# Four instead of three of eight chunk pairs by seven block products, eight slots for split weights, and the first loop pass written out

**Trace summary.** How to read it: one execution, slowest core, us unless ns; L and a number is a source line. 1 busy time by engine, 2 the same in 40 slices (tenths; PEclk the granted TensorE clock), 3 DMA queues, 4 the chain that set the end, 5 groups by cost and what they waited for, 6 DMA issues and landing times.

```text
span 1167.8 us, 16352 instructions
## 1 busy us (share of the span) xinstructions
PE 1154.0 (99%) x5648; PEld 975.7 (84%) x5648; DVE 904.3 (77%) x1215; ACT 616.5 (53%) x790; POOL 137.4 (12%) x86
## 2 busy tenths in 40 slices
PE   9999999999999999999999999999999999999996
PEld 8889989988888788888888888888888888888886
DVE  6489767767777988887878787888878787857674
ACT  6544465466465654645555454546354554547552
POOL 0222443436024100000000000000000000000111
PEclk9999999999999999999999999999999999999998
DMA  9655555454654565564646564655646464484541
GB/s 344 211 180 181 180 181 169 159 179 145 213 168 163 186 243 180 195 214 166 224 167 224 174 218 156 239 178 198 216 161 230 165 228 168 147 304 163 195 165 72
DMA packets 113116, 223.33 MB, mean 191 GB/s; under 512 B 5193, under 2 KB 6417, under 8 KB 112816
## 3 DMA queue, kind: packets, MB, share of 16 engines
q1 hardware_dynamic: 112608, 222.08, 56.3%
q10 hardware_dynamic: 464, 0.66, 0.2%
HBM read 220.63 MB, written 2.10 MB: 191 GB/s over the span
## 4 chain that ended last, share of the span: by engine, by line
PE 91%; DVE 3%; issue 2%; ACT 2%; POOL 1%; DMA 1%; SPq 0%; DVEq 0%; POOLq 0%; ACTq 0%
PE ps L1408 13%; PE ps L1410 13%; PE ps L1409 13%; PE ps L1611 12%; PE ps L1613 12%; PE ps L1612 12%; PE ps L1442 3%; PE ps L1441 3%; PE ps L1440 3%; PE ps L1450 1%; DMA arena<-in_p 1%; DVE w_lo L955 1%; ACT w_hi L664 1%; PE ps L1606 1%; PE ps L1604 1%
## 5 line engine op out<-in xcount | busy, mean ns | idle before, releaser
L664 ACT ACTIVATE w_hi<-w_raw 128x1024 fp32r<-128x1024 f32 x306 | 324.0, 1060 | 357.3 <-PE ps L1410 180.0
L955 DVE TENSOR_TENSOR w_lo<-w_raw,w_hi 128x1024 fp32r<-128x1024 f32 x270 | 339.2, 1261 | 210.7 <-ACT w_hi L664 208.9
L1611 PE MATMUL ps<-w_hi,nT_hi 128*128 128x512 f32 x350 | 137.1, 392 | 0.0
L1613 PE MATMUL ps<-w_hi,nT_lo 128*128 128x512 f32 x350 | 136.3, 389 | 0.0
L1612 PE MATMUL ps<-w_lo,nT_hi 128*128 128x512 f32 x350 | 136.2, 389 | 0.0
L1408 PE MATMUL ps<-w_hi,oT_hi 128*128 128x512 f32 x320 | 125.8, 393 | 0.0
L1410 PE MATMUL ps<-w_hi,oT_lo 128*128 128x512 f32 x320 | 124.6, 390 | 0.0
L1409 PE MATMUL ps<-w_lo,oT_hi 128*128 128x512 f32 x320 | 124.5, 389 | 0.0
L1408 PE MATMUL ps<-w_hi,nT_hi 128*128 128x512 f32 x280 | 111.4, 398 | 0.0
L1410 PE MATMUL ps<-w_hi,nT_lo 128*128 128x512 f32 x280 | 109.1, 390 | 0.0
L1409 PE MATMUL ps<-w_lo,nT_hi 128*128 128x512 f32 x280 | 109.0, 389 | 0.0
(11 more groups left out here) (240 smaller groups left out, 2283.6 us busy)
## 6 DMA issues: line engine op xcount, KB each, us to landing
w_raw<-in_w_gate SPq DMA_DIRECT2D x88, 512.0 KB, 3.9
w_raw<-in_w_up SPq DMA_DIRECT2D x88, 512.0 KB, 4.7
w_raw<-in_w_down SPq DMA_DIRECT2D x44, 1024.0 KB, 5.0
w_raw<-in_w_in SPq DMA_DIRECT2D x32, 1024.0 KB, 5.1
w_raw<-in_w_out SPq DMA_DIRECT2D x16, 1024.0 KB, 5.0
w_raw<-in_w_pgate SPq DMA_DIRECT2D x16, 1024.0 KB, 5.0
w_raw<-in_w_in SPq DMA_DIRECT2D x14, 512.0 KB, 9.6
w_raw<-in_w_ple SPq DMA_DIRECT2D x2, 1024.0 KB, 5.9
```

The costliest lines, as they stand in the source:

```text
L664: nc.scalar.activation(tiles_of(m)[0], source_of(m), ACT.Copy).then_inc(hi_ready, 1)
L955: nc.vector.tensor_tensor(lo, source_of(m), hi.bitcast(F32), ALU.subtract).then_inc(lo_ready, 1)
L1611: nc.tensor.matmul(bank[:, :], x[0], w[0], start=first, stop=False)
L1613: return nc.tensor.matmul(bank[:, :], x[1], w[0], start=False, stop=last)
```

**Old kernel.**

| | before |
|---|---|
| median time | 1170.06 us (3 runs, 1169.43 to 1171.83) |
| time of the profiled execution | 1169.63 us |
| span of the profiled execution | 1167.8 us |
| granted TensorE clock, mean | 0.997 |
| TensorE matmul busy | 1154.0 us (99%), 5648 instructions |
| TensorE weight load busy | 975.7 us (84%) |
| VectorE busy | 904.3 us (77%) |
| ScalarE busy | 616.5 us (53%) |
| GpSimd busy | 137.4 us (12%) |
| HBM read, mean rate | 220.63 MB, 191 GB/s |
| TensorE's share of the chain that ended last | 91% |

**Reference program.**

```python
a = rmsnorm(h, g_mix[i]);  z = a @ w_in[i]             # 2048 x 5120
# dilated attention on q, k, v and a causal width-31 convolution on cv, cg
h = h + jnp.concatenate([o_attn, o_conv], axis=-1) @ w_out[i]
f = rmsnorm(h, g_ffn[i])
h = h + (jax.nn.silu(f @ w_gate[i]) * (f @ w_up[i])) @ w_down[i]   # 2048 x 5632, twice; 5632 x 2048
gte = jax.nn.sigmoid(rmsnorm(h, g_ple[i]) @ w_pgate[i] + b_pgate[i])
h = h + (p[i] @ w_ple[i]) * gte
return rmsnorm(h, g_final)
```

**Patch.** The kinds of the eight chunk pairs become `PPSSPSSP`: pairs 2, 3, 5 and 6 take seven products (before: 2, 4 and 6). A panel has 32 units instead of 30. The loop's ring has eight slots, two of them in a new tensor. The first of the ten passes is written out ahead of the loop on TensorE, VectorE, ScalarE and the DMA queue. At the entry to it, the swish and product of the first panel stand ahead of the last activation part and the last weight split, and the copy of the transposed result stands between the new splits. The transposes of the small inputs stand two units later. The DMA scratch of the build is set to 2048.

```diff
@@ -61,7 +61,7 @@
 VALUE_COLUMN, GATE_COLUMN = IN_COLUMN["cv"], IN_COLUMN["cg"]
 X_TURN_AT = {1: 2, 2: 5, 3: 9}
 X_SPLIT_AT = {1: 0, 2: 5, 3: 9}
-SMALL_AT, RB_AT = 10, 15
+SMALL_AT, RB_AT = 12, 15
 WO_A = IN0 + 8 * len(IN_PANELS)
 WO_B = WO_A + 8
 WO_C = WO_B + 8
@@ -69,12 +69,12 @@
 LOOP0 = FFN0 + 16
 LOOPS = FP - 1
 QUADS = KC // 2
-QUAD_KINDS = "PPSPSPSP"
+QUAD_KINDS = "PPSSPSSP"
 QUAD_UNITS = [4 if kind == "S" else 2 for kind in QUAD_KINDS]
 QUAD_AT = [sum(QUAD_UNITS[:i]) for i in range(QUADS + 1)]
 DOWN_AT = QUAD_AT[QUADS]
 PER_LOOP = DOWN_AT + 8
-LOOP_SLOTS = 6
+LOOP_SLOTS = 8
 S_QUADS = [i for i in range(QUADS) if QUAD_KINDS[i] == "S"]
 S_FIRST, S_LAST = S_QUADS[0], S_QUADS[-1]
 PLE0 = LOOP0 + PER_LOOP * LOOPS
@@ -221,6 +221,7 @@
         ntop = sb("ntop", [P, HEADS, TT])
         den = sb("den", [P, HEADS, TT])
         rden = sb("rden", [P, HEADS, TT])
+        w_extra = sb("w_extra", [P, 2, 4, NP], F32R)
         sb("align", [P, 8])
         with nc.sbuf_tensor("arena", [P, 11504], F32) as arena:
             pass
@@ -326,9 +327,11 @@
             if in_loop(m):
                 n = (m - LOOP0) % LOOP_SLOTS
                 if n == 4:
-                    return tuple(o[:, 10:14].rearrange("p (k a) t -> p k (a t)", k=2) for o in (oT_hi, oT_lo))
+                    return tuple(o[:, 12:16].rearrange("p (k a) t -> p k (a t)", k=2) for o in (oT_hi, oT_lo))
                 if n == 5:
                     return w_more[:, 0:2], w_more[:, 2:4]
+                if n >= 6:
+                    return w_extra[:, n - 6, 0:2], w_extra[:, n - 6, 2:4]
                 return w_hi[:, n], w_lo[:, n]
             return w_hi[:, m % SLOTS], w_lo[:, m % SLOTS]
 
@@ -507,7 +510,8 @@
                         down_split(i, it)
                         load_quad(i, bass.ds(it * NP + 2 * NP, NP))
 
-            with sp.Fori(0, LOOPS - 1) as it:
+            feed_forward(0, False)
+            with sp.Fori(1, LOOPS - 1) as it:
                 feed_forward(it, False)
             feed_forward(LOOPS - 1, True)
             n = PLE0 // 2
@@ -864,6 +868,9 @@
 
             for m in range(IN0, LOOP0):
                 step(m)
+                if m == LOOP0 - 1:
+                    sc.wait_ge(rstd_ready, 3)
+                    swish_of(LOOP0)
                 for i in range(QUADS):
                     if m == A_AT[i]:
                         a_hi(i)
@@ -871,15 +878,15 @@
                     if m == S_AT[i]:
                         s_hi(n)
                 split_hi(m + AHEAD)
-            sc.wait_ge(rstd_ready, 3)
-            swish_of(LOOP0)
             for m in range(LOOP0 + SLOTS, LOOP0 + LOOP_SLOTS):
+                if m == LOOP0 + SLOTS + 2:
+                    act_hi(ACT_BANKS, 0)
                 split_hi(m)
 
-            def feed_forward(it, last):
+            def feed_forward(it, last, first=False):
 
                 for t in range(PER_LOOP):
-                    if t == 2:
+                    if t == 2 and not first:
                         act_hi(ACT_BANKS, it)
                     if t == QUAD_AT[S_LAST + 1]:
                         sc.wait_ge(half_done, LOOP0 + t + PER_LOOP * it)
@@ -897,7 +904,8 @@
                     elif t + LOOP_SLOTS - PER_LOOP < SLOTS:
                         split_hi(PLE0 + t + LOOP_SLOTS - PER_LOOP)
 
-            with sc.Fori(0, LOOPS - 1) as it:
+            feed_forward(0, False, True)
+            with sc.Fori(1, LOOPS - 1) as it:
                 feed_forward(it, False)
             feed_forward(LOOPS - 1, True)
             for m in range(PLE0, END):
@@ -1234,6 +1242,10 @@
                 for i in range(QUADS):
                     if m == NORMAL_AT[i]:
                         normalise(i)
+                if m == LOOP0 - 1:
+                    ve.wait_ge(panel_read, Q_DOWN)
+                    first_swiglu()
+                    split_lo(m + AHEAD)
                 for i in range(QUADS):
                     if m == A_AT[i]:
                         a_lo(i)
@@ -1244,17 +1256,17 @@
                     ahead = QUAD_AT[i] - LOOP_SLOTS
                     if ahead < 0 and m - LOOP0 in (ahead, ahead + 1):
                         weight_sums(m - LOOP0 - ahead, 0, i)
-                if not by_pool(m + AHEAD):
+                if not by_pool(m + AHEAD) and m < LOOP0 - 1:
                     split_lo(m + AHEAD)
-            ve.wait_ge(panel_read, Q_DOWN)
-            first_swiglu()
             for m in range(LOOP0 + SLOTS, LOOP0 + LOOP_SLOTS):
+                if m == LOOP0 + SLOTS + 2:
+                    act_lo(ACT_BANKS, 0)
                 split_lo(m)
 
-            def feed_forward(it, last):
+            def feed_forward(it, last, first=False):
 
                 for t in range(PER_LOOP):
-                    if t == 2:
+                    if t == 2 and not first:
                         act_lo(ACT_BANKS, it)
                     if t == QUAD_AT[S_LAST + 1] + 1:
                         ve.wait_ge(product_copied, 2 + 2 * it)
@@ -1293,7 +1305,8 @@
                         split_lo(PLE0 + t + LOOP_SLOTS - PER_LOOP)
                 add_down(3, it)
 
-            with ve.Fori(0, LOOPS - 1) as it:
+            feed_forward(0, False, True)
+            with ve.Fori(1, LOOPS - 1) as it:
                 feed_forward(it, False)
             feed_forward(LOOPS - 1, True)
 
@@ -1719,7 +1732,8 @@
                         rows = slice(2 * k, 2 * k + 2)
                         tokens_by_columns(LOOP0 + DOWN_AT + 2 * c + k, DOWN_BANKS[c], oT_hi[:, rows], oT_lo[:, rows], k == 0, k == 1, it)
 
-            with pe.Fori(0, LOOPS - 1) as it:
+            feed_forward(0)
+            with pe.Fori(1, LOOPS - 1) as it:
                 feed_forward(it)
             feed_forward(LOOPS - 1)
             for c in range(2):
@@ -1788,7 +1802,7 @@
     import concourse.bacc as bacc
     from concourse.bass_utils import run_bass_kernel_spmd
 
-    nc = bacc.Bacc("TRN2", target_bir_lowering=False, num_devices=1)
+    nc = bacc.Bacc("TRN2", target_bir_lowering=False, num_devices=1, dynamic_dma_scratch_size=2048)
     arrays, args = {}, []
     for name in _INS:
         a = np.ascontiguousarray(inputs[name])
```

**Predicted.** The prediction took TensorE, never waiting in the loop, to bound the kernel. Dropped matmuls 6.8, entry 1.2 and small inputs 0.3 sum to 8.3 us saved, so 1161.8 us, range 1159.3 to 1166.5.

**After the run.** About level: a run takes 0.23% less time than it did.

The changed kernel took 1168.45 us (median of 20 runs, 1167.90 to 1168.89), the kernel before 1171.28 us (20 runs beside them, 1169.43 to 1172.42). The ratio is 0.9977, 95% interval 0.9970 to 0.9984: faster by 2.8 us. The forecast was 8.3 us, and the time lies above its range (1166.5 at most). The profiled executions are 1.3 us apart in span, as that of before was a quick one for its kernel.

A forecast was written before the change was run, and what follows sets the result against it.

The forecast's parts named there:

- 30 removed matmuls at 0.227 us: On TensorE, three matmuls dropped in each of ten panels, 0.227 us apart, shorten the end directly by 6.8 us.
- VectorE at about 90%: In the loop, extra splits and sums add 4.5 us a panel of about 64, raising VectorE from 82%.
- the slots cover the deficit: At two adjacent S pairs, eight slots and surrounding P pairs cover 4 us: VectorE needs about 13.5, TensorE takes 9.5.
- the way to the other side: Lead gone at the S pairs: TensorE waits 4 us in each of ten panels, about 1202 us; chance of slower 0.07.
- the wait of 2.45 us ahead of the first transposes goes: At the entry, the SwiGLU product the transposes waited 2.45 us for now comes before 1.9 us of other work.
- a new one of about 1 us comes: At the entry, TensorE needs the second weight unit at 391.9 us and waits about 1 us for its late split.
- 1.2 us net: At the entry, the gain expected after setting the new wait against the old one removed.
- fourth set of activation sums: On GpSimd at the entry, it adds another 4 us after the third set's end at 385.3, ending at 389.3 us.
- ScalarE's half of that unit come late: At the entry, ScalarE, stopped behind GpSimd's activation sums, splits the second weight unit late; TensorE needs it at 391.9 us.
- The small inputs: Later transposes of the small inputs save a few tenths, booked as 0.3 us.

**Why the prediction was wrong.**

The direction was right and the size was not: 1161.8 us was forecast, 8.3 us less than before, and the changed kernel took 1168.45 us, 2.8 us less than before.

**The main cause: where the new tensor lies.** The step that failed: the forecast priced 30 removed matmuls at 0.227 us and took it that every other matmul keeps that pace. The count and the price hold: with the new tensor placed well, a loop pass took 63.47 us against 64.15 before, 0.68 less. But the 69 matmuls a pass that stream weights from the new slots took 396 ns instead of 389, 0.2335 us from start to start instead of 0.2267. The tensor starts 32 bytes past a multiple of 64 in each partition, and the stationary operands start at multiples of 64. Ten passes of 69 matmuls at 0.0068 us are 4.7 us; the whole pass was 0.55 us longer than in the aligned kernel, 64.02 against 63.47, as some of the first matmuls behind each such block are late too (0.230 to 0.236 us). Putting the 32-byte filler tensor `align`, which stood behind the new tensor, ahead of it, with no other edit, brought the kernel from 1168.45 to 1163.34 us. These 5.1 us are most of the 6.65 us by which the time lies above the forecast. TensorE's busy share could not show this: it was 100% of the same stretch in the kernel before, the changed one and the aligned one. What showed it were the matmuls in 100 us (451, 447, 451) and the groups kept apart by operand.

**VectorE and two S pairs in a row.** Forecast: VectorE at about 90%, the slots cover the deficit, and the way to the other side was a wait of 4 us in every pass. Measured: 88% in the stretch and not one wait in the later passes. With VectorE equally busy in the aligned kernel (88.35 of 100 us) the matmuls ran at 389 ns, so its traffic does not slow them. The Trainium skill says in "SBUF — State Buffer", section Terms, that TensorE and ScalarE have SBUF ports of their own, apart from the pair that VectorE shares with GpSimd; the aligned run agrees with it, as far as VectorE goes.

**The entry.** Forecast: the wait of 2.45 us ahead of the first transposes goes, a new one of about 1 us comes, 1.2 us net. The order of events on GpSimd was right, its fourth set of activation sums ending at 388.8 us (389.3 forecast), and so was the size, the second unit of weights coming 1.24 us late. The way was right only in part: the forecast had ScalarE's half of that unit come late, but ScalarE had it ready at 390.39 us (with VectorE's split of 1.2 us right behind it, that would have been some 0.15 us late, an estimate), and VectorE began its half at 391.42 us, held by the fourth set's split and by two sums of weights that eight slots instead of six put two units earlier. Two more waits were missed: 0.5 us for the first unit, whose split stood behind another of these weight sums (1.48 us), and 1.53 us in the first pass's down product, since VectorE carries its backlog up to there without an idle moment. Together 3.3 us of waits against 2.6 won, a loss of 0.7 us where 1.2 us were booked. The entry's new order and the written-out pass with three S pairs and six slots, without the fourth pair and its two slots, had none of these waits and took 1165.85 us, 4.8 us less than before by the medians and 3.9 us by the spans (1167.8 and 1163.9). Of the 3.9 us the vanished wait and the small inputs are 3.2. The rest lies in the first 106 us of the span, where traces of one instruction stream differ by 0.4 us.

**The small inputs.** Forecast a few tenths; alone it gave no difference that the runs can tell (0.9996, 0.9986 to 1.0006).

**The sum again**, in us and from the traces: matmuls dropped -6.8; entry's wait gone -2.6; small inputs -0.6; the waits that came with the fourth S pair and the eight slots +3.3; slow pairing of operands +5.1. That is -1.6, beside -1.3 between the two spans (1167.8 and 1166.5) and -2.8 between the medians. The kernel before varies over 3 us from run to run, and its medians lie 1.0 and 1.6 us above its profiled execution. One trace, of the kernel before with `w_more`, `a_last` and the arena 32 bytes off, shows where such time can go: behind the wait of about 2.5 us ahead of the first transposes the granted clock was at half for 3.4 us, which cost 1.7 us. The changed kernel has no such wait; that its absence gave the rest of the 2.8 us is likely and not shown. In medians, the fourth S pair with its two slots, well placed, is worth 2.5 us on top of the entry (1165.85 to 1163.34); as changed it cost 2.6 us (1165.85 to 1168.45).

**What to carry to other kernels.**

Whoever adds a tensor that a TensorE-bound loop reads looks at its start address, and at what its size does to those behind it: filler of 32 bytes at the wrong side of it took here most of what a smaller count of matmuls gave. When an engine is "100% busy" before and after, count its instructions in equal stretches and keep its groups apart by operand before looking for waits. And a change that adds once-only preparation ahead of a loop pays for it in the first pass, where the lead that the later passes live on is not there yet.

**What the runs showed of the hardware.**

A float32 matmul of 128x512 took 389 ns when the streamed and the stationary operands started at the same place within 64 bytes (both at 0, or both at 32), and 394 to 397 ns when they were 32 bytes apart there, whichever of the two had moved; from start to start 0.2267 against 0.2335 us, 3%. The stationary operand that counts is the next matmul's, whose weight load starts beside the streaming matmul. In the kernel with the stationary `a_last` 32 bytes off, the last matmul ahead of its block took 396 ns though its own two operands were aligned, and the last matmul of the block took 389 ns though its own were not, in each of ten passes. Shifting everything alike by 32 bytes cost nothing (1169.79 us), and the same address was fast or slow with the partner's. All slow pairs were 32 or 96 bytes apart modulo 128, all fast ones 0; whether 64 or 16 bytes cost anything was not tried, nor why the distance matters. The Trainium skill, "SBUF — State Buffer", section "Operand start alignment", lets a float32 operand start at any multiple of 4 bytes, as a matter of legality and not of speed. The runs agree: every placement here ran, and the cost in time is the one measured above. VectorE and ScalarE showed no such step: with the arena 32 bytes off and w_hi not, a split from the arena took 1221 ns on VectorE and 1066 ns on ScalarE, where it had taken 1220 and 1062.

In the same kernel TensorE's granted clock fell from 1.0 to 0.5, its lower level of 1.2 GHz, behind an idle time of 2.48 us, and stayed there for 3.4 us, with 13 matmuls started in 3.3 us where the kernel before has 20. The kernel before had the same wait (2.45 us) in its profiled execution and kept the full clock, so the wait alone does not bring the fall about each time.
